# Value products of three attentions with V held in TensorE and normalized probabilities streamed, outputs with features on the rows

### Which function is being tuned?

```python
# layer 1 (DSA): 16 heads of 64, one key and value head, keys chosen by an index
p = jax.nn.softmax(logits, axis=-1).astype(vg.dtype)
return jnp.einsum('bhqk,bqkd->bqhd', p, vg)
# layer 2 (SWA): 32 query heads of 64, 4 key and value heads, a sink in the softmax
p = jax.nn.softmax(jnp.concatenate([logits, sink], axis=-1), axis=-1)[..., :-1]
out = jnp.einsum('bnhgqk,bnkhd->bnqhgd', p.astype(vw.dtype), vw)
# layer 3 (MOBA): 8 heads of 128
p = jax.nn.softmax(logits, axis=-1)
```

### What was edited?

The value products of DSA and SWA hold V in TensorE (one head's 64 features, into one column half) and stream P transposed, 2 heads of 128 queries for each half; those of MOBA hold V by halves of 64 features and stream 128 queries. Outputs stand in `OP` with features on the rows, so `o_sb`, its transposes and `o_ready`, `ot_ready` are gone, and ScalarE copies `OP` to `TF` at flush step 1. The division by the sums moves from the outputs to P: VectorE does it in `L` at d = 4, for each unit, and the transposes of P wait for it (`p_scaled`). A pack is now the 4 heads of one key block. TensorE's next group waits for `ot_taken`.

```diff
     def packs(self, u):
 
-        blocks = [(h, kt) for h in range(4) for kt in range(self.units[u][1] + 1)]
-        return [blocks[k:k + 4] for k in range(0, len(blocks), 4)]
+        return [[(h, kt) for h in range(4)] for kt in range(self.units[u][1] + 1)]
...
                         transposes([L[:, u % 2, h, kt * P:(kt + 1) * P] for h, kt in packs[k]],
-                                   (p_ready, u0 + u + 1), pt_ready, (pt_taken, pk + k + 1))
+                                   (p_scaled, u0 + u + 1), pt_ready, (pt_taken, pk + k + 1))
...
                         if k == 0 and chunk % a.per == 0 and fl:
-                            pe.wait_ge(o_ready, fl)
-                        for b, (h, kt) in enumerate(packs[k]):
-                            c = (4 * (chunk % a.per) + h) * a.hd
-                            mm = by_halves(OP[:, c:c + a.hd], pts[:, (pk + k) % 2, b * P:(b + 1) * P],
-                                           v_of(4 * chunk + h, kt), start=(c == 0 and kt == 0), stop=(kt == qt))
+                            pe.wait_ge(ot_taken, fl)
+
+                        p, first = pts[:, (pk + k) % 2, :], chunk % a.per == 0 and k == 0
+                        if a.hd == HD:
+
+                            c = 2 * P * (chunk % a.per)
+                            for m in range(2):
+                                mm = pe.matmul(OP[HD * m:HD * m + HD, c:c + 2 * P].rearrange("d (a q) -> d a q", a=2),
+                                               v_of(4 * chunk + m, k),
+                                               p.rearrange("k (a m q) -> k a m q", a=2, m=2)[:, :, m, :],
+                                               start=first, stop=(k == qt), skip_group_check=True)
+                        else:
+                            for h in range(4):
+                                mm = by_halves(OP[:, h * P:(h + 1) * P], v_of(4 * chunk + h, k),
+                                               p[:, h * P:(h + 1) * P], start=(first and h == 0), stop=(k == qt))
                         mm.then_inc(pv_done, 1)
-                    if flush == 2:
-                        transposes([o_sb[:, b * P:(b + 1) * P] for b in range(4)],
-                                   (o_ready, fl + 1), ot_ready, (ot_taken, fl + 1))
...
-                    if flush == 2:
-                        act.wait_ge(ot_ready, fl + 1)
+
+                    if flush == 1:
+                        act.wait_ge(pv_done, pk0 + a.n_packs(u + 1))
                         if fl:
                             act.wait_ge(gl_ready, FLUSHED[fl - 1])
-                        act.activation(TF[:, :].rearrange("p (b q) -> p b q", b=4), PT[:, :, :],
-                                       ACT.Copy).then_inc(ot_taken, 1)
+                        act.activation(TF[:, :], OP[:, :], ACT.Copy).then_inc(ot_taken, 1)
...
                 for u, d, flush, chunk, qt, fl in due:
-                    if flush == 0:
-                        n = 4 * a.per
+                    if d == 4:
+                        c, nk = slice(4 * (chunk % a.per), 4 * (chunk % a.per) + 4), P * (qt + 1)
                         dve.wait_ge(p_ready, u0 + u + 1)
                         if a is SWA:
-                            step(dve.tensor_tensor(sums[:, fl % 2, 0:n], sums[:, fl % 2, 0:n],
-                                                   sink_e[:, fl % 2, 0:n], ALU.add))
-                        step(dve.reciprocal(r_sums[:, 0:n], sums[:, fl % 2, 0:n]))
-                        dve.wait_ge(pv_done, pk0 + a.n_packs(u + 1))
-                        if fl:
-                            dve.wait_ge(ot_ready, fl)
-                        dve.tensor_tensor(o_sb[:, :].rearrange("p (h d) -> p h d", h=n),
-                                          OP[:, :].rearrange("p (h d) -> p h d", h=n),
-                                          r_sums[:, 0:n, None].to_broadcast([P, n, a.hd]), ALU.mult)\
-                           .then_inc(o_ready, 1)
+                            step(dve.tensor_tensor(sums[:, fl % 2, c], sums[:, fl % 2, c], sink_e[:, fl % 2, c],
+                                                   ALU.add))
+                        step(dve.reciprocal(r_sums[:, c], sums[:, fl % 2, c]))
+                        dve.tensor_tensor(L[:, u % 2, :, 0:nk], L[:, u % 2, :, 0:nk],
+                                          r_sums[:, c, None].to_broadcast([P, 4, nk]), ALU.mult)\
+                           .then_inc(p_scaled, 1)
```

More of the change, by code:

```diff
@@ L372, in build @@
         pt_ready, pt_taken, pv_done = sem("pt_ready"), sem("pt_taken"), sem("pv_done")
-        o_ready, ot_ready, ot_taken, gated = sem("o_ready"), sem("ot_ready"), sem("ot_taken"), sem("gated")
+        p_scaled, ot_taken, gated = sem("p_scaled"), sem("ot_taken"), sem("gated")
         out_ready, out_done, last_squares = [sem("out_ready0"), sem("out_ready1")], sem("out_done"), sem("last_squares")
```

### What does the profiler show before the change?

The page is one execution under the profiler, slowest core; times in us unless marked ns, Lnnn a source line. Parts: engine busy times, 40 slices in busy tenths (PEclk is TensorE's granted clock), DMA queues, the critical chain, the costliest instruction groups (busy, mean ns, idle before and its releaser), DMA issues.

```text
span 2327.4 us, 38342 instructions
## 1 busy us (share of the span) xinstructions
PE 2307.4 (99%) x13836; PEld 2019.0 (87%) x13836; DVE 1515.1 (65%) x1839; ACT 1189.7 (51%) x1589; POOL 111.4 (5%) x92
## 2 busy tenths in 40 slices
PE   9999999999999999999999999999999999999997
PEld 8888898888898888888888888888888888888886
DVE  7678768777758556688755666667554555555554
ACT  6445744466654444457554544544544543543543
POOL 0004012000013000000000000012000000000000
PEclk9999999999999999999999999999999999999999
DMA  7555545554445555455555555555565565565563
GB/s 252 172 175 169 168 159 187 181 165 156 156 153 199 191 192 176 155 185 177 184 199 178 199 179 199 178 192 199 182 207 189 182 204 184 191 198 180 196 197 132
DMA packets 117668, 425.89 MB, mean 183 GB/s; under 512 B 13407, under 2 KB 13687, under 8 KB 117416
## 3 DMA queue, kind: packets, MB, share of 16 engines
q1 hardware_dynamic: 114624, 415.29, 53.5%
q0 software_dynamic: 2256, 8.48, 1.1%
q10 hardware_dynamic: 664, 0.39, 0.1%
HBM read 421.92 MB, written 2.18 MB: 182 GB/s over the span
## 4 chain that ended last, share of the span: by engine, by line
PE 96%; DVE 2%; ACT 1%; DMA 0%; issue 0%; SPq 0%; ACTq 0%; DVEq 0%
PE GP L459 48%; PE GP L466 25%; PE GP L481 15%; PE PT L551 1%; PE GP L419 1%; PE GP L420 1%; PE GP L421 1%; PE OP L427 1%; PE LOG L572 1%; DMA X<-x_dram 0%; DVE WL L1173 0%; ACT WH L814 0%; PE LOG L626 0%; PE PT L427 0%; DVE G L1239 0%
## 5 line engine op out<-in xcount | busy, mean ns | idle before, releaser
L1173 DVE TENSOR_TENSOR WL<-RAW,WH 128x1024 fp32r<-128x1024 f32 x784 | 949.9, 1241 | 687.9 <-ACT WH L814 401.0
L814 ACT ACTIVATE WH<-RAW 128x1024 fp32r<-128x1024 f32 x784 | 815.7, 1055 | 625.4 <-PE GP L459 319.9
L459 PE MATMUL GP<-H,WH 128*128 128x512 f32 x4064 | 993.0, 394 | 0.3 <-DVE S L1203 0.3
L459 PEld LDWEIGHTS GP<-H,WH 128*128 128x128 f32 x4064 | 744.0, 189 | 152.9 <-issue 6.4
L466 PEld LDWEIGHTS GP<-H,WL 128*128 128x128 f32 x4064 | 528.6, 191 | 24.5
L466 PE MATMUL GP<-H,WL 128*128 128x256 f32 x4064 | 535.6, 283 | 0.0
L481 PE MATMUL GP<-WH,G 128*128 128x512 f32 x1024 | 253.3, 389 | 0.0
L481 PEld LDWEIGHTS GP<-WH,G 128*128 128x128 f32 x1024 | 192.0, 188 | 39.6
L459 PE MATMUL GP<-G,WH 128*128 128x512 f32 x768 | 180.7, 390 | 0.0
L830 ACT ACTIVATE LO<-GP 128x512 f32<-128x512 f32 x151 | 88.8, 588 | 162.4 <-PE GP L466 162.3
L459 PEld LDWEIGHTS GP<-G,WH 128*128 128x128 f32 x768 | 142.0, 188 | 28.0
(11 more groups left out here) (246 smaller groups left out, 1370.8 us busy)
## 6 DMA issues: line engine op xcount, KB each, us to landing
RAW<-w_dram SPq DMA_DIRECT2D x784, 512.0 KB, 4.2
B<-bias_rows POOLq DMA_DIRECT2D x14, 512.0 KB, 4.5
X<-x_dram SPq DMA_DIRECT2D x4, 512.0 KB, 7.9
y_dram<-Y SPq DMA_DIRECT2D x8, 256.0 KB, 2.9
GAIN<-final_dram POOLq DMA_DIRECT2D x1, 1024.0 KB, 5.9
ONEHOT<-onehot_dram ACTq DMA_DIRECT2D x1, 148.5 KB
small<-small_dram ACTq DMA_DIRECT2D x1, 114.0 KB, 9.3
ident<-const_dram ACTq DMA_DIRECT2D x1, 64.0 KB
```

The source lines that it names most:

```text
L459: mm = pe.matmul(ps[:, n], wh[:, k, n * P:(n + 1) * P], R2[:, k0 + 4 * j + k], start=(j == 0 and k == 0), stop=False, skip_group_check=True)
L814: act.activation(WH[:, slot], RAW[:, slot], ACT.Copy).then_inc(hi_ready, 1)
L1173: dve.tensor_tensor(WL[:, slot], RAW[:, slot], WH[:, slot].bitcast(F32), ALU.subtract)\
```

### How long did it take before?

| | |
|---|---|
| median of 3 runs | 2329.22 us (2326.70 to 2330.72) |
| profiled execution | 2329.22 us, its span 2327.4 us |
| TensorE matmul busy | 2307.4 us, 99% |
| TensorE weight load busy | 2019.0 us, 87% |
| VectorE busy | 1515.1 us, 65% |
| ScalarE busy | 1189.7 us, 51% |
| GpSimd busy | 111.4 us, 5% |
| granted TensorE clock | 0.997 of full |

### What was predicted before the run?

The sum of TensorE's instructions was taken to set the end. Waits of 18.3 us, less 6.6 for output transposes and 1.1 for value products, gave +10.6 us on 2329.2: 2340 us, range 2330 to 2349.

### Did it help?

The edit cost 0.67% of the run time.

| | before | after |
|---|---|---|
| device time, median (lowest to highest), us | 2328.13 (2326.70 to 2330.72), 4 runs | 2344.05 (2343.11 to 2345.56), 4 runs |
| ratio after / before, 95% interval | | 1.0067 [1.0055, 1.0080] |
| profiled execution, us | 2329.22 | 2344.72 |
| its span, us | 2327.4 | 2342.9 |

The change makes the kernel 15.9 us slower, 0.67%. The forecast was 2340 us with a range of 2330 to 2349: the sign and the range held, the loss was forecast 5 us too small.

A forecast was written before the change was run, and what follows sets the result against it.

The forecast's parts named there:

- the output transposes: TensorE, 16 flushes: removing the transposes of outputs saves 0.41 us each, 6.6 us in all.
- a new pack: TensorE's value products, 36 packs of DSA and SWA: 0.59 us each, 0.03 less than before, 1.1 us less.
- The waits entry: Sign: TensorE waits for VectorE's scaling some 20 times, 15 to 22 us in total, longest over 3 us at SWA unit 12.
- the wait: TensorE's transposes of P wait for VectorE's scaling: 14.4 us over the units, 18.3 us with corrections.
- correction (b): ScalarE's copy to TF now stands ahead of three late units' exps: 0.5 us each for DSA 4, SWA 8; 1.8 SWA 12.
- the clock: Sign: the clock stays at its full level, with GEMMs keeping 2.79 us a tick.
- TensorE's busy time: Sign: TensorE's busy time falls by 7 to 8 us.
- 1 (the lateness goes with the work taken from VectorE: VectorE's splits no longer late without its old flush step 0; 5.5 us of wait, result -2 us, 2327; chance 0.13.
- 2 (absorbed): TensorE's wait for the scaling is absorbed, so the two savings stand alone: 2321 to 2323 us; chance 0.04.
- 3 (column halves one after the other): Value products' column halves run in sequence, each streaming its own data: 15 us + 1 on top, 2356; chance 0.06.
- 4 (load that chains): VectorE's extra work in the SWA stage delays maxima, exps and splits: 11 us on top, 2351; chance 0.04.
- 5 (twice the rate by the swap): Swapping stationary and streamed sides doubles the value products' rate: 0.31 us less a pack, 2330 us; chance 0.03.

The follow-up runs named there:

- tick3: Kernel after, with VectorE's scaling of P moved from the tick after the exps to the end of the exps' own tick: 2321.94 us, ratio 0.9976.
- copy_last: Kernel after, with ScalarE's copy of OP to TF put behind the exps of its tick instead of ahead of them: 2340.62 us, ratio 1.0047.
- filler: Kernel after, with 14 useless matmuls put into TensorE's wait ahead of SWA unit 12's transposes: 2342.04 us, ratio 1.0059.
- no_scale: Kernel after without VectorE's scaling of P, so outputs are not divided by the sums: 2319.04 us, ratio 0.9965.
- before_scaled: Kernel before, with P scaled by VectorE at tick 4 as in the kernel after, o_sb a plain copy, old layout kept: 2348.51 us, ratio 1.0086.
- before_tick3: Kernel before, with P scaled by VectorE at the end of tick 3, o_sb a plain copy, old layout kept: 2329.91 us, ratio 1.0005.
- halves: Kernel after, with the scaling of a 256-key unit split into two products of 128 keys, each with its own signal: 2337.14 us, ratio 1.0039.

### Why was the prediction right, and where its sizes were off?

**Right.** The bound, the path and the mechanism. TensorE's sum sets the end; the output transposes were worth 0.41 us at nine flushes, as forecast, and 0.36 at the seven where a GEMM's product stands ahead of them; a new pack lasts 0.59 us (0.59). The waits entry came (16 times; 19 by the weight loads' row, 20 forecast) with 17.7 us in a forecast of 15 to 22, the longest at SWA unit 12 and over 3 us. Ten of the nineteen units that lose time were met within 0.06 us, and MOBA 2 within 0.10. VectorE's extra load costs nothing outside the scaling, as said: tick3 carries it all and is faster than before.

**Mis-sized: the wait, 18.3 forecast, 20.9 measured.** The term that failed most is correction (b), the copy ahead of the exps: 0.5 us each for DSA 4 and SWA 8, 1.8 for SWA 12, and none elsewhere. These three and SWA 4 came out 1.6 us above their forecasts. By copy_last the copy's place was worth 3.6 us at the four (0.87, 0.24, 1.69 and 0.84), against 2.8. It had three faults. In DSA 4 the copy also waits for VectorE's low half, which the prediction saw for SWA 12 alone. The rows of the kernel after at DSA 4:

```profile
242.03 0.68 DVE L1245 TENSOR_TENSOR G<-TF,G 128x512 fp32r<-128x512 f32 x1
...
242.81 0.60 ACT L906 ACTIVATE TF<-OP 128x512 f32<-128x512 f32 x1 [0.75 <-DVE G L1245]
243.43 1.28 ACT L915 ACT_TABLE_LOAD   x1
...
249.99 1.23 DVE L1328 TENSOR_TENSOR L<-L,r_sums 128x1024 f32<-128x1024 f32 x1
...
251.27 0.66 PE L550 MATMUL PT<-ident,L 128*128 128x128 f32 x4 [2.56 <-DVE L L1328]
```

ScalarE idles 0.75 us for VectorE's G (L1245) before the copy, and the table load begins at 243.43. With the copy behind the exps the step is 1.89 (the terms without (b) give 1.44; there too the copy's own 0.6 us stands ahead of the next WH splits), and waiting ahead of them 2.76. Second, SWA 4 was left out because its gap (2.59) was 0.95 more than its need. But there too the copy waits for the low half (0.83 us idle before it, at 518.50), the split of tick 4 starts at 522.14 instead of 515.64, 6.50 us later, of which 4.66 are what TensorE's stream had moved by then: 1.84 us late. Less 0.95 that is 0.89, and 0.84 was measured; with the copy behind the exps it is 0. Slack that a unit has is not safe from a correction that is larger than it. Third, SWA 12 was put 0.3 too high. Three small ones: in SWA 1 and 5 a short VectorE step (q_var, 0.17 us with its handover) stands between the split and the sink's step, 0.28 more each; DSA 7 and SWA 15 cost 0.34 and 0.37 more than forecast, whose cause I did not look for further.

**Not in the prediction: the clock, 2.1 us.** It said that the clock would stay full. A wait of over 3 us was forecast, and no row of before held one, the longest being 2.0; its price beyond its own length was taken as nothing without a bound. filler shows that it is 2.1 us. The trace of before had a hint of it, since that wait of 2.0 us stands at 25 us, in a stretch with a granted clock of 0.83 (last section). The Trainium skill, TensorE: Matmul & The Clock Gate, Part 1, describes such a fall of the clock after idle time and that the work behind it pays; the trace agrees, with 0.77 in that stretch.

**Not in the prediction: 0.8 us less** ahead of the pooled GEMM: its wait for L1470 is 0.9 us after and was 1.7 before. It is as small in no_scale and tick3, and 1.4 in before_scaled and before_tick3, so it goes with the layout. Why was not tested.

**A sign that failed**: TensorE's busy time was to fall by 7 to 8 us and fell by 1.6. The work taken away is there (-7.4). But 2.1 us of low clock lengthen the busy time, so do the small steps (0.7), and 3.2 us of the waits (20.9 in steps, 17.7 in the row) lie under the modelled ends of the matmuls ahead of them and do not show as idle: together -1.4. In tick3 it falls by 9.7 us: the 7.4, and most of the 2.5 of low clock that its profile lacks.

**Rivals.** 1 (the lateness goes with the work taken from VectorE, below 12 us of waits): 17.7; and before_scaled, where flush step 0 is kept as a copy that waits for the products, has 13.1. At the longest waits the rows show ScalarE late, with its table load and exps and the copy ahead of them; copy_last shows the copy's share, and no run moved the exps. 2 (absorbed): no. 3 (column halves one after the other): a pack would be 1.0 us, it is 0.59. 4 (load that chains): tick3 has the load and not the waits. 5 (twice the rate by the swap): 0.59 and not 0.31. The rule of the Trainium skill (TensorEngine Tiling (Array Packing), When to Use Tiling) thus brings 0.03 us a pack here, where both column halves were in use already.

### What carries over to other kernels?

When a step is put between two that were neighbours, look not only at its length but at what stands ahead of it in its engine's queue at that tick: the same 28 products cost 25 us behind the split, and 3 at the end of the tick before, where VectorE idled. A step that waits for another engine (here a copy) belongs behind the one on the way to the bound, not ahead of it, even if both are due in one tick. And when a change makes the bounding engine wait for some microseconds in one piece, bound what the clock will add.

### What did the runs show of the hardware?

- Behind one wait of 4.3 us TensorE's granted clock was at the lower of its two levels (1.2 GHz, against 2.4): eight products of 128x512 took 3.56 us, and 1.92 with the wait filled. In halves a wait of 3.8 us at the same place and in copy_last one of 2.6 us cost 1.5 us each in that way. The length of the wait alone does not decide it: in tick3 a wait of 2.57 us at that place cost nothing, as its rows show, and in the kernel after, waits of 2.56 us (DSA 4), 1.62 (MOBA 0) and 1.31 (DSA 0) were followed by no such loss.

```profile
619.00 0.66 PE L550 MATMUL PT<-ident,L 128*128 128x128 f32 x4 [2.57 <-DVE L L1366]
619.41 2.08 PE L458 MATMUL GP<-H,WH 128*128 128x512 f32 x8
621.33 1.11 PE L465 MATMUL GP<-H,WL 128*128 128x256 f32 x8
```

- A short gap can do it as well, in some executions. In the profile of before there are two such places, one behind the wait of 2.0 us at 25 us, one at 440 us. The stretches around them, of before and then of no_scale (columns as above; the granted clock is 0.83, and 1.00):

```profile
20.00:30.00 10.00, 7.96 (x35) 6.51 (x34) 9.02 (x12) 7.32 (x9) 0.00 (x0) 0.83 0.53 163
440.00:450.00 10.00, 10.00 (x69) 8.71 (x68) 6.77 (x10) 3.25 (x5) 0.00 (x0) 0.83 0.65 215
```
```profile
20.00:30.00 10.00, 8.42 (x47) 7.16 (x47) 9.05 (x11) 7.32 (x9) 0.00 (x0) 1.00 0.48 163
440.00:450.00 10.00, 10.00 (x59) 8.37 (x59) 8.14 (x17) 3.94 (x6) 0.00 (x0) 1.00 0.60 188
```

  The rows of the second, and the same place in tick3:

```profile
439.65 1.10 PE L427 MATMUL PT<-pair,SQ 128*64 128x2 f32 x32 [0.87 <-ACT SQ L1000]
440.68 3.05 PE L459 MATMUL GP<-H,WH 128*128 128x512 f32 x8
443.53 1.76 PE L466 MATMUL GP<-H,WL 128*128 128x256 f32 x8
```
```profile
436.38 1.10 PE L426 MATMUL PT<-pair,SQ 128*64 128x2 f32 x32 [0.86 <-ACT SQ L1006]
437.41 2.11 PE L458 MATMUL GP<-H,WH 128*128 128x512 f32 x8
439.36 1.11 PE L465 MATMUL GP<-H,WL 128*128 128x256 f32 x8
```

  The wait and the 32 small products are the same, and the GEMM behind them loses 1.5 us in the one and nothing in the other. Executions of one kernel lie up to 5.7 us apart (copy_last), and such places may be why; no run tested it. It also sets how closely two profiles can be compared here: of the 10.2 us between the spans of no_scale and before, 2.5 are the two places, 1.0 at 25 us and 1.5 at 440, that no_scale does not have. The kernel after and before have both, so their difference of 15.5 us holds none of it.
- Two column halves that each stream 256 columns of their own data run side by side, their starts 7 ns apart: 0.59 us for a pack, against 0.62 with a shared length of 64 columns and four times the matmuls.
